# V rows of experts picked exactly twice gathered once, in a decoder block with a product-key expert layer

## The edit

An expert that is picked exactly twice by the core's 8192 picks has its V row gathered once. VectorE writes one-hot rows of each pick's two key indices (`one_hot`, `claim`), and TensorE sums over all picks a 128 x 128 table in which each expert's entry is the sum of the names of its picks (`claim_experts`). A pick looks its expert up in the table (TensorE, `turn_first`, `look_up`; VectorE, `read_out`), takes its own name off, and so knows whether it has exactly one partner and which (`decide`). The earlier of the two becomes a guest: its V index is put out of the table's bounds, so that the gather leaves its row out, and its coefficient is added to a second table (`send`, `post_gates`, `collect`) from which the later one, the host, reads it and lays it in the guest's token column of its own `spread` row (`lay_out`). Two partners within unit 0 are both gathered. The table must be whole before V0 can be gathered, so all four units are chosen during U0 and the tiles go in the order U0, U1, U2, then U3 and V0 alternating, V1, V2, V3. ScalarE no longer scales `spread`; VectorE forms it after GELU.

```diff
+def _tiles():
+    u = [[("u", unit, k) for k in range(TOPK)] for unit in range(UNITS)]
+    v = [[("v", unit, k) for k in range(TOPK)] for unit in range(UNITS)]
+    seq = u[0] + u[1] + u[2]
+    for k in range(TOPK):
+        seq += [u[3][k], v[0][k]]
+    return seq + v[1] + v[2] + v[3]
...
@@ gpsimd @@
-            for unit in range(UNITS):
-                pool.wait_ge(expert_ready, unit + 1)
-                for table, first in ((exp_u, n_u(unit, 0)), (exp_v, n_v(unit, 0))):
...
+            for tile in TILES:
+                kind, unit, k = tile
+                n = PLACE[tile]
+                if k == 0:
+                    pool.wait_ge(expert_ready if kind == "u" else expert_v_ready, unit + 1)
+                pool.wait_ge(*freed(n))
...
+                    pool.indirect_dma_start(
+                        ring[n % RING][:, :], None, exp_v,
+                        bass.IndirectOffsetOnAxis(ap=expert_v[:, unit, k:k + 1], axis=0),
+                        bounds_check=N_EXP - 1, oob_is_err=False).then_inc(gathered[n % RING], 16)
@@ tensor @@
+            def claim_experts(unit):
...
+                for k in range(TOPK):
+                    m = pe.matmul(sc[:, 0, 0:NKEY], hot_a[:, k, :], claims[:, k, :], start=unit == 0 and k == 0,
+                                  stop=unit == UNITS - 1 and k == TOPK - 1)
+            def look_up(unit, again=False):
...
+                for group in range(4):
+                    n = n_look(unit, group, again)
...
+                        pe.wait_ge(look_read, n - 1)
...
+                    for q in range(4):
+                        m = pe.matmul(z[:, group % 2, P * q:P * q + P], hot_at[:, 4 * group + q, :],
+                                      (gates if again else table)[:, :], start=True, stop=True)
+            beside = {
+                (0, 3): lambda: (turn_first(1), look_up(1)), (0, 6): lambda: post_gates(1), (0, 8): lambda: look_up(1, True),
+                (0, 15): lambda: turn_first(2), (1, 0): lambda: look_up(2), (1, 2): lambda: post_gates(2),
+                (1, 4): lambda: look_up(2, True),
+                (1, 7): lambda: (turn_first(3), look_up(3)), (1, 9): lambda: post_gates(3), (1, 11): lambda: look_up(3, True),
+            }
             for unit in range(UNITS):
                 for k in range(TOPK):
+                    if (unit, k) in beside:
+                        beside[unit, k]()
                     w = slot(n_v(unit, k))
-                    pe.wait_ge(a_ready, TOPK * unit + k + 1)
+                    if k == 0:
+                        pe.wait_ge(spread_ready, unit + 1)
@@ vector @@
+            def one_hot(dst, unit, half):
+                return dve.tensor_tensor(dst[:, :, :], con[:, K_COUNT:K_COUNT + NKEY].unsqueeze(1).to_broadcast([P, TOPK, NKEY]),
+                                         half_id[:, unit, half, :].unsqueeze(2).to_broadcast([P, TOPK, NKEY]), ALU.is_equal)
+            def weighed_claims(unit, weight, done):
+                for k in range(TOPK):
+                    m = dve.tensor_scalar(claims[:, k, :], con[:, K_COUNT:K_COUNT + NKEY], half_id[:, unit, 1, k:k + 1],
+                                          weight[:, k:k + 1], ALU.is_equal, ALU.mult)
+                m.then_inc(done, 1)
+            def mark(unit):
...
+                one_hot(hot_a, unit, 0).then_inc(again_ready, 1)
+                link(one_hot(hot_b, unit, 1))
+            def read_out(unit, dst, again=False):
+                for group in range(4):
...
+                    for q in range(4):
+                        k, c = 4 * group + q, P * q
+                        m = dve.scalar_tensor_tensor(out=z[:, group % 2, c:c + P], in0=z[:, group % 2, c:c + P], scalar=1.0,
+                                                     in1=hot_b[:, k, :], op0=ALU.mult, op1=ALU.mult,
+                                                     accum_out=dst[:, k:k + 1])
+                    m.then_inc(look_read, 1)
+            def decide(unit):
+                read_out(unit, found)
+                link(dve.tensor_tensor(other[:, :], found[:, :], names(unit), ALU.subtract))
...
+                dve.scalar_tensor_tensor(out=expert_v[:, unit, :], in0=guest[:, :], scalar=float(ABSENT), in1=eid[:, :],
+                                         op0=ALU.mult, op1=ALU.add).then_inc(expert_v_ready, 1)
+            def send(unit):
...
+                link(dve.tensor_tensor(coef[:, 0, :], share[:, unit, :], hid_g[:, unit, :], ALU.mult))
+                link(dve.tensor_tensor(coef[:, 1, :], coef[:, 0, :], guest[:, :], ALU.mult))
+                weighed_claims(unit, coef[:, 1, :], gates_weighed)
+                link(dve.tensor_tensor(coef[:, 2, :], coef[:, 0, :], coef[:, 1, :], ALU.subtract))
+            def lay_out(unit):
+                link(own_rows(unit))
+                link(dve.tensor_tensor(at_token[:, :, :], ..., token[:, :]..., ALU.is_equal))
+                read_out(unit, taken[:, 0, :], True)
+                link(dve.tensor_tensor(taken[:, 1, :], taken[:, 0, :], host[:, :], ALU.mult))
+                link(dve.tensor_tensor(at_token[:, :, :], at_token[:, :, :], taken[:, 1, :]..., ALU.mult))
+                dve.tensor_tensor(spread[:, unit, :, :], spread[:, unit, :, :], at_token[:, :, :], ALU.add)\
+                    .then_inc(spread_ready, 1)
...
             choose(0)
+            claim(0)
+            weigh(0)
             choose(1)
+            claim(1)
+            weigh(1)
             dve.wait_ge(x2_ready, 4)
-            for unit in range(UNITS):
-                hidden(unit)
-                if unit + 2 < UNITS:
-                    choose(unit + 2)
+            hidden(0, 0, 8)
+            choose(2)
+            claim(2)
+            weigh(2)
+            hidden(0, 8, 16)
+            choose(3)
+            claim(3)
+            weigh(3)
+            hidden(1, 0, 6)
+            mark(0)
+            hidden(1, 6, 10)
+            decide(0)
+            hidden(1, 10, 16)
+            send(0)
+            own_rows(0).then_inc(spread_ready, 1)
+            hidden(2, 0, 8)
+            collect(0)
+            hidden(2, 8, 16)
+            hidden(3, 0, 2)
+            mark(1)
+            hidden(3, 2, 4)
+            decide(1)
+            hidden(3, 4, 6)
+            send(1)
+            hidden(3, 6, 8)
+            collect(1)
+            hidden(3, 8, 10)
+            lay_out(1)
+            hidden(3, 10, 14)
+            mark(2)
+            hidden(3, 14, 16)
+            for unit in range(2, UNITS):
+                if unit > 2:
+                    mark(unit)
+                decide(unit)
+                send(unit)
+                collect(unit)
+                lay_out(unit)
```

More of the change, by code:

```diff
@@ L80 @@
 K_FREQ = K_IOTA + TOPK
-N_CONST = K_FREQ + ROT // 2
+K_SLOT = K_FREQ + ROT // 2
+K_COUNT = K_SLOT + UNITS * TOPK
+N_CONST = K_COUNT + NKEY
+PICKS = UNITS * TOPK * P
+CLAIM = 2 * PICKS
+ABSENT = 1 << 20
+N_EXP = NKEY * NKEY
 V_Q, V_GB, V_GA, V_LN1G, V_LN1B, V_LN2G, V_LN2B, V_GLU, V_KV, V_KV_OWN, V_HALO_VALUE, V_HALO_GATE = range(12)
@@ L93 @@
 ROUNDER = 1.5 * 2.0 ** 23
+def _tiles():
[5 more added lines that the diff above has]
+    return seq + v[1] + v[2] + v[3]
+TILES = _tiles()
+PLACE = {tile: N_W + i for i, tile in enumerate(TILES)}
 def build(nc, x_t, pos, weights, exp_u, exp_v, rows_in, row_sel_in, params, consts, own, out):
@@ L116, in build @@
         ones = fixed("ones", [P, P])
+        uT_at = at[0]
         uT = fixed("uT", [P, KC, T])
@@ L119, in build @@
         y = fixed("y", [P, 2, B])
+        gates_at = at[0]
         gb = fixed("gb", [P, 2, B])
@@ L123, in build @@
         ln_b = fixed("ln_b", [P, 2, B])
+        mT_at = at[0]
         mT = fixed("mT", [P, KD // 2, P])
@@ L149, in build @@
         x1 = fixed("x1", [P, 2, B])
+        at_token = fixed("at_token", [P, TOPK, T])
         assert at[0] <= end
@@ L182, in build @@
         spread = fixed("spread", [P, UNITS, TOPK, T])
+        rq_at = at[0]
         rq = fixed("rq", [P, 2, 2 * NKEY])
@@ L195, in build @@
         pick = fixed("pick", [P, 2, TOPK, TOPK])
-        sel = fixed("sel", [P, 2, TOPK])
         expert = fixed("expert", [P, UNITS, TOPK], U32)
         ex = fixed("ex", [P, 2, TOPK])
-        share = fixed("share", [P, TOPK])
+        share = fixed("share", [P, UNITS, TOPK])
         esum = fixed("esum", [P, UNITS, 2])
@@ L202, in build @@
         hid_g = fixed("hid_g", [P, UNITS, TOPK])
-        assert max(end, at[0]) <= nc.sbuf_usable_end, (end, at[0], nc.sbuf_usable_end)
+        claims = fixed("claims", [P, TOPK, NKEY])
+        table = fixed("table", [P, NKEY])
+        gates = fixed("gates", [P, NKEY])
+        half_id = fixed("half_id", [P, UNITS, 2, TOPK])
+        expert_v = fixed("expert_v", [P, UNITS, TOPK], U32)
+        end = max(end, at[0])
+        assert end <= nc.sbuf_usable_end, (end, nc.sbuf_usable_end)
+        at[0] = uT_at
+        found = fixed("found", [P, TOPK])
+        other = fixed("other", [P, TOPK])
```

(227 more changed lines are left out.)

4 lines of the change are left out of this document (1 added, 3 removed).

## The program it belongs to

```python
def _peer_chunk(xc, w_peer_q, sub_keys_1, sub_keys_2, expert_u, expert_v):
    C = xc.shape[0]
    q = (xc @ w_peer_q).reshape(C, PEER_HEADS, 2, HALF_KEY)      # 8 heads, 2 x 128
    s1 = jnp.einsum('chd,nd->chn', q[:, :, 0], sub_keys_1)       # 128 keys in each half
    s2 = jnp.einsum('chd,nd->chn', q[:, :, 1], sub_keys_2)
    v1, i1 = lax.top_k(s1, TOPK)                                 # TOPK = 16
    v2, i2 = lax.top_k(s2, TOPK)
    cand = (v1[..., :, None] + v2[..., None, :]).reshape(C, PEER_HEADS, TOPK * TOPK)
    cidx = (i1[..., :, None] * N_KEYS + i2[..., None, :]).reshape(C, PEER_HEADS, TOPK * TOPK)
    best, pos = lax.top_k(cand, TOPK)
    eidx = jnp.take_along_axis(cidx, pos, axis=-1).reshape(C, PEER_HEADS * TOPK)
    g = jax.nn.softmax(best, axis=-1).reshape(C, PEER_HEADS * TOPK)
    u = expert_u[eidx]                                           # 16384 experts x 2048, f32
    h = jnp.einsum('cd,ced->ce', xc, u)
    a = jax.nn.gelu(h, approximate=False) * g
    return jnp.einsum('ce,ced->cd', a, expert_v[eidx])
# x <- LN2(alpha * x + this)
```

## Where the time went without the edit

| what | before |
|---|---|
| device time, median of 3 | 758.18 us (757.88 to 759.12) |
| span of the profiled execution, slowest core (core 6) | 757.3 us |
| spans of the 8 cores | 752.3 to 757.3 us |
| PE busy | 421.7 us (56%) |
| DVE busy | 268.9 us (36%) |
| ACT busy | 77.8 us (10%) |
| POOL busy | 156.3 us (21%) |
| HBM read | 249.68 MB, 330 GB/s over the span |

### Profiler output for the unedited kernel

The page is one execution under the profiler, slowest core; times in us unless marked ns, Lnnn a source line. Parts: engine busy times, 40 slices in busy tenths (PEclk is TensorE's granted clock), DMA queues, the critical chain, the costliest instruction groups (busy, mean ns, idle before and its releaser), DMA issues.

```text
span 757.3 us, 5144 instructions; the slowest of 8 cores (752.3 to 757.3 us)
## 1 busy us (share of the span) xinstructions
PE 421.7 (56%) x2060; PEld 135.7 (18%) x2060; DVE 268.9 (36%) x418; ACT 77.8 (10%) x194; POOL 156.3 (21%) x135
## 2 busy tenths in 40 slices
PE   4799998887666666794604660036610076300664
PEld 0122332332111221452301110001100011000111
DVE  0500696221000000267578007781057600377002
ACT  0000012541000010020212000120001100010100
POOL 0000000000000000033587232323222233275100
PEclk9899999999999999898656996559975599855898
DMA  8999999999999999999999999999999999999992
GB/s 249 340 346 345 339 335 337 343 341 340 334 344 346 348 338 332 340 345 344 331 338 340 343 341 329 338 338 340 346 340 328 338 346 341 341 334 341 333 344 78
DMA packets 35213, 250.54 MB, mean 331 GB/s; under 512 B 4050, under 2 KB 4306, under 8 KB 4854
## 3 DMA queue, kind: packets, MB, share of 16 engines
q0 software_dynamic: 18432, 134.23, 51.8%
q1 hardware_dynamic: 16758, 115.99, 45.0%
HBM read 249.68 MB, written 0.52 MB: 330 GB/s over the span
## 4 chain that ended last, share of the span: by engine, by line
DMA 77%; PE 8%; DVE 7%; POOL 4%; issue 1%; SPq 1%; ACT 0%; DVEq 0%; POOLq 0%
DMA ring<-weights 35%; DMA ring<-exp_v,expert 26%; DMA ring<-exp_u,expert 16%; POOL ring L315 4%; PE z L344 2%; DVE prod L879 2%; DVE uc L880 2%; PE sc L614 2%; PE z L394 1%; DVE ring L1049 1%; PE z L397 1%; PE yps L364 1%; PE misc L364 0%; PE sc L367 0%; PE tr L421 0%
## 5 line engine op out<-in xcount | busy, mean ns | idle before, releaser
L614 PE MATMUL sc<-ring,spread 128*64 128x512 f32 x512 | 132.4, 646 | 239.6 <-DMA ring<-exp_v,expert 211.0
L1049 DVE SCALAR_TENSOR_TENSOR ring<-ring,x 128x2048 f32<-128x2048 f32 x64 | 146.8, 2294 | 185.3 <-DMA ring<-exp_u,expert 185.3
L315 POOL DMA_INDIRECT ring<-exp_u,expert x64 | 68.0, 1062 | 332.7 <-DVE expert L1034 211.8
L315 POOL DMA_INDIRECT ring<-exp_v,expert x64 | 86.8, 1356 | 101.2 <-DVE ring L1049 74.4
L344 PE MATMUL z<-ring,xT 128*64 128x512 f32 x384 | 90.6, 602 | 21.6 <-DMA ring<-weights 21.6
L614 PEld LDWEIGHTS sc<-ring,spread 128*64 128x64 f32 x512 | 33.5, 145 | 338.7 <-DMA ring<-exp_v,expert 295.8
L344 PE MATMUL z<-ring,x1T 128*64 128x256 f32 x256 | 36.0, 443 | 13.4 <-DMA ring<-weights 12.0
L344 PE MATMUL z<-ring,mT 128*64 128x512 f32 x128 | 31.0, 604 | 17.8 <-DMA ring<-weights 17.1
L344 PEld LDWEIGHTS z<-ring,xT 128*64 128x64 f32 x384 | 24.4, 136 | 73.8 <-DMA ring<-weights 37.2
L748 ACT ACTIVATE hid_g<-hid 128x8 f32<-128x8 f32 x8 | 1.7, 208 | 299.1 <-DVE ring L1049 299.1
L364 PE MATMUL yps<-ring,xT 128*64 128x512 f32 x64 | 19.1, 676 | 14.6 <-DMA ring<-weights 14.6
(11 more groups left out here) (209 smaller groups left out, 286.3 us busy)
## 6 DMA issues: line engine op xcount, KB each, us to landing
ring<-weights SPq DMA_DIRECT2D x108, 1024.0 KB, 33.7
xT<-x_t SPq DMA_DIRECT2D x1, 1152.0 KB, 10.7
ring<-exp_u,expert POOLq DMA_INDIRECT x64, 40.9
ring<-exp_v,expert POOLq DMA_INDIRECT x64, 40.3
out<-y SPq DMA_DIRECT2D x2, 256.0 KB, 2.1
xT<-x_t SPq DMA_DIRECT2D x1, 384.0 KB, 3.9
par<-params SPq DMA_DIRECT2D x1, 272.0 KB, 13.8
row_sel<-row_sel SPq DMA_DIRECT2D x1, 108.0 KB
```

The costliest lines, as they stand in the source:

```text
L315: pool.indirect_dma_start(ring[n % RING][:, :], None, table, bass.IndirectOffsetOnAxis(ap=expert[:, unit, k:k + 1], axis=0)).then_inc(gath ...
L614: m = pe.matmul(sc[T * e:T * e + T, b, :], spread[:, unit, k, :], w[:, c:c + B], start=False, stop=last)
L1049: dve.scalar_tensor_tensor(out=row, in0=row, scalar=1.0, in1=x2[:].rearrange("p c f -> p (c f)"), op0=ALU.mult, op1=ALU.mult, accum_out=hi ...
```

## A guess before measuring

The prediction took the expert stage as bound by its gathers, with DMA engines 0.99 busy. 758 - 28 (rows left out) + 5 (uneven engines) + 1 (look-ups) = 736 us, range 727 to 752.

## Timing with the edit

New time over old: 0.9747, so faster.

The changed kernel takes 739.36 us (median of 4 executions, 736.0 to 741.94) against 758.03 us for the kernel before on the same chip; the ratio is 0.9747, 95% interval 0.973 to 0.9765. It is 18.7 us, 2.5%, faster. In the profiled executions core 1, now the slowest, goes from 754.7 to 737.2 us.

A forecast was written before the change was run, and what follows sets the result against it.

The forecast's parts named there:

- What bounds the kernel: Expert stage: bound by its gathers, DMA engines 0.99 busy at 336 to 341 GB/s, 3.1 us a tile.
- How many rows go: V gathers: some 1240 experts hit exactly twice, 15 in 16 pairs count, so some 1160 of 8192 rows go.
- What a row is worth: V gathers: the guests' rows left out, 9.5 MB, are worth 28 us at the gathers' rate.
- The strongest way to the other side: Gathers: an out-of-bounds row costs as much as one gathered, or VectorE starves the ring; about 765 us; chance of slower 0.14.
- Uneven engines: V gathers: left-out rows lie unevenly over units and DMA engines, a tile waits for its fullest engine; 5 us off the gain.
- The look-ups of units 2 and 3: After U3: a serial chain of about 55 us holds TensorE at V1, some 12 tiles waiting; charged 1 us.
- The added VectorE work: VectorE: 25 us a unit, some 95 us; during U0 to U2 14 slots should just absorb it.

## Looking back

### Why the forecast of 736 us was right, and which steps of it were not

The main cause of the gain is that 1114 to 1211 V rows of 8 KB a core (1136 on core 1) are no longer moved, in a kernel whose DMA engines were 0.99 to 1.00 busy throughout the expert stage. With only those rows gathered again, and all the added work and the new order of the tiles kept, the kernel took 758.54 us, 1.0007 times the kernel before (0.9996 to 1.0018), instead of 739.36 us. A second effect works against the gain: from 630 to 660 us TensorE, which does look-ups and waits for VectorE between them, frees too few slots of the ring, and the DMA engines of core 1 lose 8.9 us. This stretch is called the hole below. (A V tile is one gather of 128 rows of expert_v, which TensorE consumes; a U tile is one of expert_u, for VectorE.)

- **What bounds the kernel (right).** The forecast took the gathers as the bound and priced bytes; added compute got a price only where it might empty the ring. VectorE's busy time grew from 268.9 to 372.7 us and TensorE's from 421.7 to 499.1 us, and both were free as long as the ring did not run dry.
- **How many rows go (right).** It reckoned, from 8192 picks falling evenly on 16384 experts, with some 1160 rows; the packets of the eight cores show 1114, 1136, 1184, 1192, 1162, 1200, 1211 and 1190.
- **What a row is worth (right).** It reckoned with 28 us. In the packet records of core 1 an 8192-byte packet of the gathers takes 383.7 ns on average and a left-out row still makes a packet of 4 bytes that takes 9.0 ns: 1136 x 374.7 ns / 16 engines = 26.6 us. The strongest way to the other side, a left-out row that costs as much as a gathered one, did not happen. The Trainium skill, "DMA: Bandwidth & Descriptors", section "Bandwidth", gives about 10.5 ns a packet for a transfer of 4 KB issued from GpSimd. That is the time of the whole transfer over its 64 packets, where the 9.0 ns here is the record of one packet, so the two lie close but do not measure the same thing; the 9.0 ns is what counts here.
- **Uneven engines (wrong for this kernel).** The forecast took off 5 us because a tile waits for the DMA engine with the most rows left. With rows left out the DMA share is 0.99 at 610 to 630 us and again at 660 to 700 us, so nothing is lost there. Only at the end do engines finish apart: in the last 20 us before the last V tile landed they were idle for 4.9 us (mean of the cores) in the kernel before and for 2.6 us after. Against the kernel before the term is therefore a gain of 2.2 us and no loss. It was hidden, not absent: with the look-ups at later V tiles, and so no hole, the idle time was 6.0 us, against 3.3 us with all rows gathered. On cores 0 and 1, the slowest with the later look-ups, it was 7.8 and 7.4 us against 2.8 and 3.4 us, which is 4 to 5 us, about the size that the forecast gave it. These two kernels also differ in where the look-ups stand, so unevenness as the cause is argued and not shown. The Trainium skill, "DMA: Bandwidth & Descriptors", section "The descriptor swizzle", says that each engine writes its own fixed eight partitions of such a tile, plus one completion descriptor. The 128 x 16 = 2048 packets of the gathers beyond the 16384 rows agree with the completion descriptor; which engine moved which row no run here shows.
- **The look-ups of units 2 and 3 (wrong, and the largest miss).** The forecast saw that TensorE would fall some 12 tiles behind in the V tiles of unit 1 and charged 1 us, since the ring has 14 slots and TensorE catches up later. A tile that has landed and waits still holds its slot, so 12 waiting tiles leave two in flight, and catching up later does not give back DMA time that has passed. From 630 to 660 us the DMA share was 0.93, 0.44 and 0.74 on core 1: 8.9 us lost, and in that time each gather was released by TensorE's next V tile. The chain on VectorE and TensorE behind the last U tile, put at about 55 us, ran from 590 to 656 us, which is 66 us. TensorE then caught up at 1.73 us a tile and first waited for a gather again at 697 us, by when the DMA time was lost. Moving the same look-ups to later V tiles closed the hole (DMA share 0.99 to 1.02 from 630 to 660 us on all cores) and gave 734.21 us; moving them to earlier ones widened it, from 7.1 to 24.4 us in the mean of the cores, and gave 755.39 us.
- **The added VectorE work (right).** Some 95 us were forecast and 372.7 - 268.9 = 103.8 us came. During the U tiles of units 0 to 2 it filled VectorE (49.4 of 50 us) and the DMA share stayed 0.99, as forecast; the other half of the strongest way to the other side, VectorE starving the ring, did not happen either.

So two terms missed in opposite directions: 28 - 5 - 1 was 22 us of gain, and 18.7 us came. For uneven engines 5 us were taken off where 2.2 us were gained, and for the look-ups 1 us where 8.9 us of DMA time were lost on core 1. That these two nearly cancelled, and the sum lay within 3.4 us of the time, is luck. On core 1 the last V tile landed at 727.4 instead of 744.7 us, 17.3 us earlier. The account is 26.6 us of rows, plus 1.6 us of less waiting at the end (2.4 against 4.0 us), less 8.9 us of hole: 19.3 us. The 8192-byte packets that remain took a little longer, 383.7 instead of 382.8 ns in the 15248 of the gathers and 383.9 instead of 383.8 ns in the 13824 of the weights, together 1.0 us over 16 engines. The last 1.0 us is idle time of the DMA engines in many small pieces outside the hole.

Of the gain of 26.6 us the hole thus took a third, but closing it returned only 5.2 us of device time. In the mean of the cores the hole was 7.1 us, the idle time before the last landing rose from 2.6 to 6.0 us when it was closed, and the spans fell by 3.5 us. Both kernels with a hole had little idle time at the end (2.6 us, and 3.2 us with the look-ups at earlier tiles), which fits engines with more rows catching up during the hole; no run tested that by itself.

### What to carry to other kernels

In a kernel bound by transfers, price a change first in bytes, and let added compute cost nothing until it holds a buffer. Then ask for each stretch how many ring slots are in flight, which is the slots less the tiles that have landed and wait. When a consumer stops for other work, the transfers stop as that number reaches zero (DMA share 0.06 from 640 to 650 us on core 7 with the look-ups at earlier tiles), and its later speed does not repair it: there the hole grew by 17.3 us in the mean of the cores and the time by 16.0 us. Side work on the consumer belongs in small pieces, as late as the result that it delivers allows.

### What the runs showed of the hardware

- A row whose index lies outside the bounds is not free but nearly so: it keeps its packet (18432 in both kernels), of 4 bytes and 9.0 ns instead of 8192 bytes and 383.7 ns. GpSimd's time for such a gather does not fall (0.99 us for most of them in the V stages, 0.94 us before).
- The page's line "HBM read" did not see the rows left out: it reads 249.78 MB in the changed kernel and the same 249.78 MB with all rows gathered, where the packets moved 241.43 and 250.73 MB. For indices out of bounds only the lines on packets and queues tell.
- The clock shows in short matmul work between waits. The 32 matmuls that sum the guests' coefficients (`post_gates`) took 6.38 us in the changed kernel, at a granted clock of 0.58; in the 4 us before them TensorE was busy for 0.42 us. With the later look-ups the same 32 took 3.84 us at a granted clock of 1.00:

```profile
603.98:610.36 6.38, 6.38 (x34) 6.26 (x36) 0.03 (x1) 0.00 (x0) 0.00 (x0) 0.58 0.98 358
...
604.31:608.15 3.84, 3.84 (x34) 3.72 (x36) 0.00 (x0) 0.00 (x0) 0.00 (x0) 1.00 1.00 331
```

So most of the 6.38 us ran at 1.2 instead of 2.4 GHz. This agrees with the Trainium skill, "TensorE: Matmul & The Clock Gate", "Part 1: The HAM clock gate", by which the throttled clock is the default and activity releases it.
